# A hybrid decoder layer on eight cores: another order of the opening, of the pooling branch and of the weight loads, and a last step moved from GpSimd to VectorE

## The diff under test

- `front`: squares are all made by ACT, input quarter by input quarter, with pairs of modulation blocks between them; the first unit's projection (`z0`) is accumulated pair by pair as h of P becomes ready, with its weights in the fourth slot and the modulation in the other three. Five of eight pairs of M's h are made in `front_end`, after the first unit's evictions.
- `S1A`: a unit asks for the projection weights of the following unit before its own gate weights.
- Pooling goes from the window of 16 to that of 2; the first group's projection stands before the last recurrent unit, and the first gate block before the last two groups' maps. In `merge` the order of the two gates and of the two up-projections is swapped.
- Reciprocal norms are made by ACT as exp(-0.5 ln(x)) in place of square root on ACT and reciprocal on DVE.
- `out_chunks` runs on DVE alone.

```diff
-    def wload(self, wten, nb, kch=16, kp=0):
-        i = self.w_next
-        self.w_next = (i + 1) % len(self.wslots)
+    def wload(self, wten, nb, kch=16, kp=0, fixed=None):
+        i = self.w_next if fixed is None else fixed
+        if fixed is None:
+            self.w_next = (i + 1) % self.w_rot
         slot = self.wslots[i]
...
+    def rsqrt(self, r, b, nb, n, after):
+        t = self.A(r, self.ap_ps(b, n), AF.Ln, scale=1.0 / D, bias=EPS, after=after)
+        self.release(b, nb, [t])
+        return self.A(r, r, AF.Exp, scale=-0.5, after=[t])
...
-        def stats(xv, n, t_x, b, nb, groups):
...
-            ta = self.A(self.rstd[:, 0:n], self.ap_ps(b, n), AF.Sqrt, scale=1.0 / D, bias=EPS, after=[tok, P.cur("dve")])
...
-            tr = P.op("dve", lambda e: e.reciprocal(out=self.rstd[:, 0:n], in_=self.rstd[:, 0:n]), [ta])
...
-        t_np = stats(xp, NP, t_xp, 0, 2, [(0, 512), (512, NP)])
-        t_nm = stats(xm, N, t_xm, 2, 3, [(0, 512), (512, 1024), (1024, N)])
...
-        for i in range(8):
-            self.ada_item(1, i, bank)
-            fin = self.ada_item(0, i, bank ^ 1)
...
+        def squares(q, name, xv, n, t_x, b, nb, groups):
+            for k in range(4 * q, 4 * q + 4):
+                s = k % 2
+                tq = self.A(sq[s][:, 0:n], xv[:, k, 0:n], AF.Square, after=[t_x[q], sq_free[s]])
+                for gi, (c0, c1) in enumerate(groups):
+                    d = [tq, t_one] + (self.bfree(b, nb) if k == 0 and gi == 0 else [])
+                    last[name] = self.MM(self.ap_ps(b, c1 - c0, c0), self.ones[:], sq[s][:, c0:c1], k == 0,
+                                         k == DK - 1, d, gi == len(groups) - 1)
+                sq_free[s] = last[name]
...
+        fin = [None] * 8
+        self.w_rot = 3
+        z0w = []
+        def ada_pair(i):
+            self.ada_item(1, i, 7)
+            fin[i] = self.ada_item(0, i, 7)
+            if i == 0:
+                z0w.append(self.wload(self.w_in, 4, fixed=3))
...
+        def z0(i):
+            w, wt, wi = z0w[0]
+            for k in (2 * i, 2 * i + 1):
+                for c in range(2):
+                    for gi, (c0, c1) in enumerate(gP):
+                        d = [wt] + self.t_hp[k] + (self.bfree(z0b[c], 2) if k == 0 and gi == 0 else [])
+                        t = self.MM(self.ap_ps(z0b[c], c1 - c0, c0), w[:, k, c * 128:(c + 1) * 128], hp[:, k, c0:c1],
...
+        P_ = ("p", xp, NP, t_xp, 4, 2, gP)
+        M_ = ("m", xm, N, t_xm, 4, 3, gM)
+        squares(0, *P_)
+        ada_pair(0)
+        squares(1, *P_)
+        squares(2, *P_)
+        ada_pair(1)
+        squares(3, *P_)
+        tr = self.rsqrt(self.rstd[:, 0:NP], 4, 2, NP, [last["p"], self.t_sl])
+        normed(range(DK), xp, NP, tr, t_np)
+        h_prev(0)
+        h_prev(1)
+        squares(0, *M_)
+        ada_pair(2)
+        z0(0)
+        z0(1)
+        h_prev(2)
+        squares(1, *M_)
+        squares(2, *M_)
+        ada_pair(3)
+        z0(2)
+        h_prev(3)
+        squares(3, *M_)
+        tr = self.rsqrt(self.rstd[:, 0:N], 4, 3, N, [last["m"], t_np[DK - 1]])
+        ada_pair(4)
+        z0(3)
+        h_prev(4)
+        normed(range(0, 6), xm, N, tr, t_nm)
+        ada_pair(5)
+        z0(4)
+        h_prev(5)
+        h_main(0)
+        normed(range(6, 11), xm, N, tr, t_nm)
+        ada_pair(6)
+        z0(5)
+        h_prev(6)
+        h_main(1)
+        h_main(2)
+        normed(range(11, DK), xm, N, tr, t_nm)
+        ada_pair(7)
+        z0(6)
+        h_prev(7)
+        z0(7)
+        self.z0_jobs = [(b, P.cur("pe")) for b in z0b]
+        self.z0_wi = 3
+        self.w_rot = 4
+        self.t_front_u = [P.cur("act"), P.cur("dve")]
+        self.h_left = lambda: [h_main(i) for i in range(3, 8)]
+        self.ada_queue = [(m, i) for m in (2, 3, 4, 5) for i in range(8)]
...
+    def front_end(self):
+        P = self.P
+        self.h_left()
+        self.t_h15 = self.A(self.h15[:, :, 0:15], self.hp[:, :, NP - 15:NP], AF.Copy, after=self.t_hp[DK - 1])
         self.t_front = [P.cur("act"), P.cur("dve")]
...
-            wsl, wt, wi = self.wload(self.w_in, 4 + blk)
+            if i + 1 < 16:
+                w_next.append(self.wload(self.w_in, 4 + units[i + 1][1]))
...
+            if i == 0:
+                jobs = self.z0_jobs
+            else:
+                wsl, wt, wi = w_next.pop(0)
...
         self.t_ylru = []
         S1A(0)
+        self.front_end()
         S1B(0)
         S1A(1)
         P1(0)
...
                 S1A(i + 2)
+                if i == 2:
+                    self.t_wgrp = self.ld(wgrp, self.w_grp, "wgrp", after=self.t_front, eng="pool")
...
+            if i == 14:
+                self.pool_first(info[14]["fin"] + [info[14]["pe_g"], info[15]["xcb"], u_out[0]])
             if i + 1 < 16:
                 self.ada_step(2 if i < 2 else 1)
                 P1(i + 1)
...
-        self.t_ypool = []
-        Z(0)
-        ev = E(0)
-        for g in range(4):
...
-            dt = W(g, ev)
...
-            G(g, dt)
...
+        self.t_ypool = [None] * 8
+        Z(3)
+        ev3 = E(3)
+        def rest():
+            Z(2)
+            dt3 = W(3, ev3)
+            ev2 = E(2)
+            Z(1)
+            ev1 = E(1)
+            G(3, dt3)
+            dt2 = W(2, ev2)
+            Z(0)
+            ev0 = E(0)
+            G(2, dt2)
+            dt1 = W(1, ev1)
+            self.merge_first()
+            G(1, dt1)
+            dt0 = W(0, ev0)
+            G(0, dt0)
+            self.t_pool = [P.cur("act"), P.cur("dve"), P.cur("pe")]
+            self.store(self.o_pool_p, self.hist_pool[:], self.t_pool)
+            self.t_stp_out = self.store(self.o_pool_s, stp, self.t_pool)
+        self.pool_rest = rest
...
+    def merge_first(self):
+        self.gb = [self.f32(O_GB, SN), self.f32(O_GB + 4 * SN, SN), self.rstd[:], self.f32(O_GB + 3 * 4 * SN, SN)]
+        self.merge_ring = Ring([0, 3])
+        self.merge_gates = self.gates(20, 2, [self.t_lru])
...
         for q in range(8):
-            tg = {}
-            for (nb, bi) in ((12 + q, 0), (20 + q, 2)):
-                wsl, wt, wi = self.wload(self.w_in, nb)
...
+            tg = dict(self.merge_gates) if q == 0 else self.gates(20 + q, 2, prev)
+            tg.update(self.gates(12 + q, 0, prev))
             self.ada_step(2)
-            for (wten, kch, opnd, t_op, bi) in ((self.w_pup, 8, y_pool, self.t_ypool, 0),
-                                                (self.w_lup, 16, y_lru, self.t_ylru, 2)):
+            for (wten, kch, opnd, t_op, bi) in ((self.w_lup, 16, y_lru, self.t_ylru, 2),
+                                                (self.w_pup, 8, y_pool, self.t_ypool, 0)):
                 wsl, wt, wi = self.wload(wten, q, kch)
...
         def rstd_of(hf, b, tok, prior=None):
             n = halves[hf]["n"]
             r = rst[hf][:, 0:n]
-            ta = self.A(r, self.ap_ps(b, n), AF.Sqrt, scale=1.0 / D, bias=EPS, after=[tok, prior])
-            self.release(b, 2, [ta])
-            return P.op("dve", lambda e: e.reciprocal(out=r, in_=r), [ta])
+            return self.rsqrt(r, b, 2, n, [tok, prior])
...
             for k in range(DK):
-                t2, st = out_chunks("A", "pool", k, 1, x1_of(k).unsqueeze(1), tr, [x1_tok(k)])
+                t2, st = out_chunks("A", k, 1, x1_of(k).unsqueeze(1), tr, [x1_tok(k)])
...
         ffn_down("B", Ring([0, 2, 4]), 6, ftB, [halves["A"]["t_y"]])
         tr = last_rstd("B")
-        for eng, k in (("pool", 10), ("dve", 0), ("dve", 2), ("dve", 4), ("pool", 12), ("dve", 6), ("dve", 8),
-                       ("dve", 14)):
-            out_chunks("B", eng, k, 2, x1b[:, k:k + 2, 0:NB], tr, xb_tk[k:k + 2])
+        for k in range(0, DK, 2):
+            out_chunks("B", k, 2, x1b[:, k:k + 2, 0:NB], tr, xb_tk[k:k + 2])
```

More of the change, by code:

```diff
@@ L59 @@
 R_BYTES = O_XCB + 4 * 2 * SN
-O_YPOOL = O_AG
-O_STP = O_YPOOL + 8 * 2 * SN
-O_DB = O_STP + 8 * SEQS * 15 * 4
+O_YPOOL = O_AG + 4 * 4 * SN
+O_STP = O_AG
+O_DB = O_AG + 2 * 4 * SN
 PU = 15 + NPR + SEQS * 23
@@ L65 @@
 O_PS = O_PU + 4 * 4 * PU
-O_GB = O_AG + 8 * 2 * SN
+O_GB = O_AG
 O_MERGED = O_YLRU + 16 * 2 * SN
@@ L84 @@
 assert O_WGRP + 4096 <= O_HP and O_HP + 16 * 2 * SP_ <= O_U
-assert O_DB + 2 * 2 * SN <= O_WGRP and O_PS + 2 * 4 * PU <= R_BYTES
-assert O_GB + 4 * 4 * SN <= O_WGRP and O_MERGED + 16 * 2 * SN <= R_BYTES
+assert O_STP + 8 * SEQS * 15 * 4 <= O_DB and O_YPOOL + 8 * 2 * SN <= O_WGRP and O_PS + 2 * 4 * PU <= R_BYTES
+assert O_GB + 4 * 4 * SN <= O_YPOOL and O_MERGED + 16 * 2 * SN <= R_BYTES
 assert O_XST + NXST * 4 * SB_ <= O_X1SU and O_X1SU + 2 * 4 * SB_ <= O_MERGED
@@ L362, in build @@
             self.lru()
-            self.pool_branch()
+            self.pool_rest()
             self.merge()
@@ L416, in front @@
         t_sel = self.ld(self.sel[:], self.sel_d, "sel")
-        t_inv = self.ld(self.invc[:], self.invc_d, "invc")
-        self.t_ld = [t_cv, t_sel, t_inv]
+        self.t_ld = [t_cv, t_sel]
         xp = self.f32v(O_XP, 16, SP_)
```

(118 more changed lines are left out.)

10 lines of the change are left out of this document (1 added, 9 removed).

## The program it belongs to

```python
def _layer(x, c, ...):                      # D_MODEL 2048, D_FF 6144
    ada = (jax.nn.silu(c) @ w_ada + b_ada)[:, None, :]
    shift1, scale1, gate1, shift2, scale2, gate2 = jnp.split(ada, N_ADA, axis=-1)
    h = rmsnorm(x, g_pre1) * (1.0 + scale1) + shift1
    z = h @ w_in
    u_pool, u_lru, g_pool, g_lru = jnp.split(z, [1024, 3072, 5120], axis=-1)
    y_pool, new_pool = pool_mix(pool_buf, u_pool, start, w_pool_grp, pool_scale)  # windows 2, 4, 8, 16
    xc, new_lru_buf = causal_dwconv(lru_buf, u_lru, w_lru_conv, b_lru_conv)
    y_lru, new_h = rglru(lru_h, xc, w_rg, b_rg, w_ig, b_ig, lru_lambda)
    merged = sigmoid(g_pool) * (y_pool @ w_pool_up) + sigmoid(g_lru) * (y_lru @ w_lru_up)
    x = x + gate1 * rmsnorm(merged @ w_out, g_post1)
    h = rmsnorm(x, g_pre2) * (1.0 + scale2) + shift2
    upc, new_ffn_buf = causal_dwconv(ffn_buf, h @ w_ffn_up, w_ffn_conv, b_ffn_conv)
    gt, val = jnp.split(upc, 2, axis=-1)
    f = jax.nn.gelu(gt, approximate=True) * val
    return x + gate2 * rmsnorm(f @ w_ffn_down, g_post2), ...
```

## Where the time went without the edit

| | before |
|---|---|
| time, median of 3 executions | 2574.0 us (2573.1 to 2828.79) |
| time of the profiled execution | 2588.78 us |
| its span, slowest core | 2587.2 us |
| busy: PE / DVE / ACT / POOL | 2251.0 / 1138.6 / 896.4 / 209.9 us |
| chain that ended last | PE 79%, DMA 9%, DVE 5%, ACT 5%, issue 2% |
| mean granted TensorE clock, core 0 | 0.928 |

### Its profile

How to read it: one execution, slowest core, us unless ns; L and a number is a source line. 1 busy time by engine, 2 the same in 40 slices (tenths; PEclk the granted TensorE clock), 3 DMA queues, 4 the chain that set the end, 5 groups by cost and what they waited for, 6 DMA issues and landing times.

```text
span 2587.2 us, 42331 instructions; the slowest of 8 cores (2541.5 to 2587.2 us)
## 1 busy us (share of the span) xinstructions
PE 2251.0 (87%) x16896; PEld 1146.0 (44%) x16896; DVE 1138.6 (44%) x2198; ACT 896.4 (35%) x1207; POOL 209.9 (8%) x317
## 2 busy tenths in 40 slices
PE   2214998897889999999889999999997999999994
PEld 0012444443445555555445555555553455555552
DVE  1841687998521121111255666650005766663004
ACT  1142677888320000001354454441103344442101
POOL 0000000000000000000000000000003310000002
PEclk8556788998989999999999999999998999999997
DMA  9576554456336555457888997779876987779972
GB/s 245 145 125 104 106 110 92 92 110 102 74 69 112 105 101 95 91 97 143 159 176 147 187 165 133 131 131 180 132 123 109 194 166 133 133 134 168 196 130 83
DMA packets 61969, 338.44 MB, mean 131 GB/s; under 512 B 7504, under 2 KB 8016, under 8 KB 28240
## 3 DMA queue, kind: packets, MB, share of 16 engines
q0 software_dynamic: 39888, 273.17, 61.0%
q1 hardware_dynamic: 21888, 62.56, 7.5%
HBM read 586.69 MB, written 22.17 MB: 235 GB/s over the span
## 4 chain that ended last, share of the span: by engine, by line
PE 79%; DMA 9%; DVE 5%; ACT 5%; issue 2%; POOL 0%; SPq 0%; another core or an unknown queue 0%; ACTq 0%; DVEq 0%; POOLq 0%
PE ps_all L253 79%; ACT sb_R L230 4%; DVE sb_R L233 3%; DMA sb_w<-w_ada 3%; DMA sb_w<-w_lru_up 2%; DMA sb_R<-xp 2%; DMA sb_w<-w_ffn_up 1%; ACT L230 1%; DVE sb_rstd L454 1%; DMA sb_w<-w_in 1%; DVE sb_rstd L916 0%; DVE sb_R L236 0%; DVE sb_R L256 0%; SPq L262 0%; ACT sb_rstd L230 0%
## 5 line engine op out<-in xcount | busy, mean ns | idle before, releaser
L253 PE MATMUL ps_all<-sb_R,sb_w 128*128 128x512 bf16 (+4 forms) x14592 | 2078.3, 304 | 63.9 <-DMA sb_w<-w_in 22.1
L253 PEld LDWEIGHTS ps_all<-sb_R,sb_w 128*128 128x128 bf16 x14592 | 1045.9, 98 | 1080.9 <-issue 177.8
L230 ACT ACTIVATE sb_R<-ps_all 128x128 f32<-128x128 f32 (+6 forms) x424 | 222.1, 556 | 965.1 <-PE ps_all L253 918.1
L236 DVE SCALAR_TENSOR_TENSOR sb_R<-sb_R,sb_cvec 128x450 f32<-128x450 f32 (+3 forms) x576 | 396.3, 733 | 60.6 <-ACT sb_R L230 49.0
L233 DVE TENSOR_TENSOR sb_R<-sb_R 128x577 bf16<-128x577 f32 (+10 forms) x154 | 186.6, 1216 | 224.4 <-ACT sb_R L230 162.4
L230 ACT ACTIVATE sb_R<-sb_R 128x578 f32<-128x578 f32 (+9 forms) x200 | 191.6, 970 | 120.0 <-DMA sb_R<-xp 40.4
L230 ACT ACTIVATE sb_wsm<-ps_all 128x577 bf16<-128x577 f32 (+1 forms) x64 | 41.8, 654 | 443.6 <-PE ps_all L253 443.4
L230 ACT ACTIVATE sb_R<-ps_all,sb_cvec 128x577 f32<-128x577 f32 (+4 forms) x184 | 170.0, 924 | 26.3 <-DVE sb_R L233 14.5
L233 DVE TENSOR_TENSOR sb_R<-sb_R,sb_mod 128x128 f32<-128x128 f32 x96 | 28.0, 291 | 299.6 <-ACT sb_R L230 294.6
L253 PE MATMUL ps_all<-sb_R,sb_ones 128*128 128x512 bf16 (+3 forms) x144 | 41.7, 404 | 103.5 <-DVE sb_R L233 65.5
L243 DVE TENSOR_SCALAR sb_mod<-ps_all,sb_cvec 128x17 f32<-128x17 f32 x96 | 18.0, 229 | 256.7 <-PE ps_all L253 256.0
(11 more groups left out here) (59 smaller groups left out, 759.0 us busy)
## 6 DMA issues: line engine op xcount, KB each, us to landing
sb_w<-w_ffn_up POOLq DMA_DIRECT2D x96, 1024.0 KB, 10.9
sb_w<-w_ada POOLq DMA_DIRECT2D x48, 1024.0 KB, 12.0
sb_w<-w_ffn_down POOLq DMA_DIRECT2D x48, 1024.0 KB, 9.7
sb_w<-w_in POOLq DMA_DIRECT2D x36, 1024.0 KB, 15.1
sb_w<-w_out POOLq DMA_DIRECT2D x16, 1024.0 KB, 10.0
sb_R<-xm SPq DMA_DIRECT2D x4, 2312.0 KB, 67.6
sb_R<-xp SPq DMA_DIRECT2D x4, 2048.0 KB, 44.3
sb_w<-w_lru_up POOLq DMA_DIRECT2D x8, 1024.0 KB, 9.9
```

The lines of the kernel that those rows point to most:

```text
L230: return self.P.op("act", lambda e: e.activation(out=out, in_=in_, func=func, **kw), after)
L236: return self.P.op("dve", lambda e: e.scalar_tensor_tensor(out=out, in0=in0, scalar=scalar, in1=in1, op0=op0, op1=op1), after)
L253: return self.P.op("pe", lambda e: e.matmul(out, lhsT=lhsT, rhs=rhs, start=start, stop=stop), after, signal)
```

## Expected

TensorE was taken to bound the kernel, so the change is worth the TensorE idle time removed: 63 + 30 + 22 + 7 + 4 (earlier reciprocals) = 126 us, 2574 to 2448 us, range 2408 to 2495.

## Measured

The kernel now needs 2.9% less time.

The changed kernel takes 2499.39 us (median of 4 executions, 2497.91 to 2500.47) against 2573.55 us for the kernel before in the same comparison. The ratio is 0.9714, 95% interval 0.9695 to 0.9733: 74 us or 2.9% faster, where 2448 us was forecast and 2408 to 2495 us was the range. Ratios here leave out executions in which one die ran at a lower clock than the other.

A forecast was written before the change was run, and what follows sets the result against it.

The forecast's parts named there:

- Opening: From the input statistics through the first block: mixing modulation loads with statistics takes 31 + 14 + 18 = 63 us off.
- Pooling: Last recurrent unit and pooling, 517 to 776 us: widest window first fills TensorE's idle 22 and 20 us, recovering about 30.
- Half A's last step: First half's last step: moved to VectorE, it no longer delays second-half weight loads in GpSimd's queue; 22 us with neighbouring wait.
- End: Kernel's last step: without GpSimd's company about 4 us shorter, logarithm and exponential for the reciprocal some 3 us; 7 together.
- Clock: Later stages: denser work holds the granted clock at 0.92, not 1.00; 155 us more, about 2603 us; slower 0.02.

## Afterwards

### Why the forecast was right about the direction and too high on the size

**Opening: right in kind, over 10 us too high.** The forecast took 63 us off the opening: 31 us of transfer time that was lost while the statistics ran, a 14 us wait for the first block's weights, and 18 us of that block's multiplication. It added 4 us for reciprocal norms ahead of the end. Measured: the third unit's block starts 59 us earlier on the slowest core (273.87 to 214.56 us) and 53 us earlier in the mean of the eight cores. With the statistics put first again, the kernel took 2531 to 2537 us instead of 2499 and that block started 32 us later in the mean. The remaining 21 us come with the early weights and with norms that no longer use VectorE's reciprocal, which took 6.55 and 7.39 us on the path before; no run tells these apart.

A part of what is missing stands in the trace. The forecast let the five postponed pieces of h run beside the next block's matmuls at no cost. In program order they stand ahead of the first unit's convolution, and TensorE, with its block done, waits 11.77 us for that convolution. ScalarE and VectorE with the last pieces of h, VectorE's convolution, and TensorE behind it, in the changed kernel:

```profile
185.64 11.46 ACT L230 ACTIVATE sb_R<-sb_R,sb_mod 128x1027 bf16<-128x1027 f32 x10
...
197.34 8.02 DVE L236 SCALAR_TENSOR_TENSOR sb_R<-sb_R,sb_cvec 128x1021 f32<-128x1021 f32 x6
...
207.06 1.86 PE L253 MATMUL ps_all<-sb_R,sb_wsm 128*128 128x512 bf16 x4 [11.77 <-DVE sb_R L250]
```

Before, all pieces of h were made ahead of the first block, and there was no such wait. No run isolates this.

**The step that was missing: the first P units (the first eight recurrent units) give back some 20 us.** The forecast let the recurrent units follow the opening at their old pace. Asking for the next unit's weights ahead of a unit's own gate weights, a part of the change, had no price in it. There are four weight slots; a block asked for one unit ahead holds one of them a unit longer, and the modulation loads behind it in GpSimd's queue wait until a block is finished. TensorE waited 34.6 us for modulation weights between 210 and 420 us, against 6.4 before. With each unit asking for its own weights again these waits were 10.8 us and the kernel took 2482.0 us, 17 us less than the change. So this part of the change costs time. In the traces these units take 156.3 us in the mean of the eight cores, against 133.9 us before and 135.4 us with each unit asking for its own weights.

**Pooling: 30 us forecast, under 5 us found (174.5 to 169.7 us in the mean of the cores).** The forecast counted idle time of TensorE, 42 us in two windows, and took most of it for free room. Only 33 us of it lie in the stretch that was reordered, from the last unit's block to the merge. The largest waits there, 11.09 us ahead of the last unit's gates and 10.99 us for the last additions of pooling, were for VectorE. The projection of the widest pooling group, put ahead of the last unit's gates, was to fill the first, but the room was not free: a projection fills the PSUM banks that the next matmuls need, and by the code ScalarE may empty them only when the unit before is done with the space that it writes to. TensorE waited 11.08 us after the early projection, and the last unit's gates came 18 us later. Within that wait ScalarE stood 5.66 us for a load of the pooling state that is issued only then; no run takes it out. With that projection put behind the gates the stretch took 161.3 us in the mean: the early projection had cost some 8 us. The kernel took 2498.2 us even so, the same within the intervals; in its trace the slowest core lost that time again beside half A's last step. What the stage did gain is the end: the wait for the last group's additions fell from 10.99 to 5.83 us.

**Half A's last step: right.** 22 us were forecast, 24.0 us are in the two traces, and with the step back on GpSimd the kernel was 24 us slower by the ratios and 19 us by the traces of four cores. The cause is program order: the weight loads stood in GpSimd's queue behind arithmetic that waited for a norm. On VectorE the step is not free on every core either: there VectorE waits in program order for residuals that are still being loaded, up to 7.17 us on the slowest core of the changed kernel, where TensorE then stood for 1.67 us. With the widest group's projection put behind the last gates it was 8.65 and 5.14 us on that kernel's slowest core.

**End: nearly right.** 7 us were forecast, 5.5 found. Beside GpSimd a VectorE operation on two operands took 3.26 us, and 1.36 us once GpSimd was done; the reciprocal of 3.77 us became an exponential of 0.69 us. Lines of VectorE and ScalarE in the last step before, then after:

```profile
2554.10 3.77 DVE L916 RECIPROCAL sb_rstd<-sb_rstd 128x578 f32<-128x578 f32 x1 [1.67 <-ACT sb_rstd L230]
...
2559.58 3.26 DVE L233 TENSOR_TENSOR sb_R<-sb_R 128x1156 f32<-128x1156 f32 x1 [0.24 <-DVE sb_R L233]
...
2576.84 1.36 DVE L233 TENSOR_TENSOR sb_R<-sb_R 128x1156 f32<-128x1156 f32 x1 [0.24 <-DVE sb_R L233]
```
```profile
2471.24 0.69 ACT L230 ACTIVATE sb_rstd<-sb_rstd 128x578 f32<-128x578 f32 x1
...
2473.77 1.36 DVE L233 TENSOR_TENSOR sb_R<-sb_R 128x1156 f32<-128x1156 f32 x1 [0.24 <-DVE sb_R L233]
```

The Trainium skill, page "SBUF — State Buffer", section "SBUF: two separate sides", says that a VectorE operation with two SBUF inputs and a GpSimd operation that reads SBUF exclude each other for a whole instruction. The traces agree: 3.26 us beside GpSimd's operations of 3.43 to 3.54 us, 1.36 us alone.

**Not forecast: the merge.** With its two up-projections swapped it takes 430.5 us on every core, against 430.8 to 438.9 us before: 8.4 us gained on the slowest core, 4.1 us in the mean. Waits for the weights of the recurrent up-projection, 5.5 us between 770 and 1200 us on the slowest core before, are gone. No run isolated this.

**Clock: did not happen.** The forecast's way to a slower kernel, a granted clock of 0.92 kept through the later stages, did not come: it is 1.00 from 776 to 1164 us and from 1294 to 2400 us in the changed kernel.

The kernel is faster for two reasons that runs bear out: the opening (53 us in the mean of the cores, 32 of them from mixing the modulation with the statistics) and the step taken off GpSimd's queue (19 to 24 us). It misses the forecast by 51 us for three: pooling gave 25 us less than counted, the weights asked for a unit ahead gave back 17 us by the run and 22 us by the traces, and the opening with its norms gave some 14 us less than the 67 us counted. The merge and the part behind it gave some 8 us more than forecast.

### What to carry to other kernels

Idle time of an engine is room for more work only if the buffers that this work needs are free in that time as well; look up what the next operation waits for before counting the gap. Asking for a load earlier has a price where slots are few and one queue issues all loads in order: name the load that then comes later. Arithmetic that may wait does not belong in a queue that also issues the loads of the limiting engine, and on another engine it still holds back what stands behind it there. Work that is postponed comes to stand ahead of other work: look up what.

### What the runs showed of the hardware that was not expected

One core can run long at a lower granted clock than its neighbours with the same program: before, cores 0 and 1 were granted 0.80 to 0.82 from 260 to 453 us and the others 0.92 to 1.00, and a block of 64 matmuls took 16.95 us on core 0 and 13.95 us on core 5. In the profiled execution of the changed kernel all eight cores show 0.95 to 1.00 from 323 to 388 us. (From 260 to 323 us, where TensorE waited for weights, its cores show 0.74 to 0.86.) A trace of the slowest core can so hold time that is not the program's: core 0 began the third P unit's block 4.9 us behind core 5 and the first M unit's block 12.6 us behind it (415.66 against 403.03 us).
